# Retention re-ordered into steps of 512 tokens: key transposes placed later, x and the identity first in the load queue, output-projection weights loaded during the last head

**Profiler page.** The page is one execution under the profiler, slowest core; times in us unless marked ns, Lnnn a source line. Parts: engine busy times, 40 slices in busy tenths (PEclk is TensorE's granted clock), DMA queues, the critical chain, the costliest instruction groups (busy, mean ns, idle before and its releaser), DMA issues.

```text
span 2730.6 us, 37608 instructions; the slowest of 8 cores (2708.4 to 2730.6 us)
## 1 busy us (share of the span) xinstructions
PE 2166.2 (79%) x10152; PEld 942.6 (35%) x10152; DVE 1109.6 (41%) x1998; ACT 1162.3 (43%) x2193; POOL 1069.6 (39%) x1448
## 2 busy tenths in 40 slices
PE   1469797992899997586788986766677788898999
PEld 0234343441444443242233442322222223344444
DVE  3535353441212244045566241347756566313122
ACT  2324343451332123243767633434665676753111
POOL 1234444441032242697532225994442341203332
PEclk9689898996999998897899998886888899999999
DMA  7150402007635455631325276301121123227543
GB/s 159 54 66 21 62 20 45 18 26 148 147 53 112 100 85 129 140 47 16 47 31 93 32 172 166 47 8 24 16 32 16 16 47 63 31 49 226 84 73 87
DMA packets 134569, 191.83 MB, mean 70 GB/s; under 512 B 10592, under 2 KB 109792, under 8 KB 134112
## 3 DMA queue, kind: packets, MB, share of 16 engines
q0 software_dynamic: 97744, 96.77, 24.4%
q1 hardware_dynamic: 36624, 92.66, 10.3%
HBM read 246.85 MB, written 39.32 MB: 105 GB/s over the span
## 4 chain that ended last, share of the span: by engine, by line
PE 56%; issue 12%; POOL 9%; ACT 9%; DVE 8%; DMA 4%; SPq 1%; DVEq 0%; ACTq 0%; POOLq 0%
PE pf L878 13%; PE pf L890 13%; PE pf L815 7%; PE pf L866 4%; PE pf L794 4%; PE pf L937 2%; ACT nmask L1142 2%; PE pf L947 2%; PE pf L939 2%; DMA rwo<-ret_w_out 2%; PE pf L949 2%; PE pf L922 2%; POOL rt L1552 1%; POOL rt L1549 1%; PE pf L958 1%
## 5 line engine op out<-in xcount | busy, mean ns | idle before, releaser
L890 PE MATMUL pf<-wdn,uT 128*128 128x512 bf16 x2048 | 504.8, 401 | 6.0 <-POOL uT L1517 6.0
L878 PE MATMUL pf<-hT,wup 128*128 128x512 bf16 x2048 | 494.1, 395 | 0.5 <-ACT rl L1059 0.5
L1517 POOL TENSOR_TENSOR uT<-rl 128x512 bf16<-128x512 f32 x256 | 270.0, 1055 | 477.2 <-ACT rl L1059 475.5
L1283 DVE TENSOR_TENSOR xacc<-xacc,pf 128x512 f32<-128x512 f32 x256 | 175.4, 686 | 389.8 <-PE pf L890 389.5
L1059 ACT ACTIVATE rl<-pf 128x512 f32<-128x512 f32 x256 | 151.9, 593 | 346.9 <-PE pf L878 344.0
L890 PEld LDWEIGHTS pf<-wdn,uT 128*128 128x128 bf16 x2048 | 204.5, 102 | 269.3 <-issue 61.5
L878 PEld LDWEIGHTS pf<-hT,wup 128*128 128x128 bf16 x2048 | 202.8, 101 | 253.6 <-issue 39.1
L1164 ACT ACTIVATE ebuf<-pf 128x512 bf16<-128x512 f32 x272 | 157.6, 594 | 107.6 <-PE pf L939 104.1
L1447 POOL TENSOR_SCALAR nst<-nst 128x1 f32<-128x1 f32 x64 | 14.9, 233 | 393.0 <-ACT hb L993 392.2
L922 PE MATMUL pf<-kiT,qiT 64*128 64x512 bf16 (+3 forms) x320 | 105.6, 387 | 69.4 <-DVE score L1337 36.6
L1337 DVE SCALAR_TENSOR_TENSOR score<-pf,wall,score 128x512 f32<-128x512 f32 (+3 forms) x160 | 107.0, 669 | 130.9 <-ACT pf L1124 128.6
(11 more groups left out here) (169 smaller groups left out, 3376.8 us busy)
## 6 DMA issues: line engine op xcount, KB each, us to landing
wup<-mlp_w_up POOLq DMA_DIRECT2D x32, 1024.0 KB, 8.8
wdn<-mlp_w_down POOLq DMA_DIRECT2D x32, 1024.0 KB, 8.5
xacc<-xs SPq DMA_DIRECT2D x24, 512.0 KB, 11.0
xb<-x SPq DMA_DIRECT2D x16, 512.0 KB, 3.8
og<-ogs SPq DMA_DIRECT2D x64, 128.0 KB, 1.8
ogb<-og SPq DMA_DIRECT2D x16, 512.0 KB, 7.0
xs<-xacc SPq DMA_DIRECT2D x16, 512.0 KB, 3.7
win<-dsa_w_in POOLq DMA_DIRECT2D x8, 1024.0 KB, 11.6
```

Of the source, the lines that this page charges most:

```text
L878: ins = pe.matmul(out=bank[:], lhsT=wup[j // 4][:, k, j % 4 * 128:(j % 4 + 1) * 128], rhs=hTh[2 * l][half][:, k, tb * 512:(tb + 1) * 512], ...
L890: ins = pe.matmul(out=bank[:], lhsT=uT[:, j, tl * 128:(tl + 1) * 128], rhs=wdn[part][:, j, :], start=(j == 0), stop=(j == NJ - 1))
L1283: dve.tensor_tensor(out=xacc[:, tl, sl], in0=xacc[:, tl, sl], in1=pf[BANK[u]][:], op=ALU.add).then_inc(*dn_a.up())
L1517: pool.tensor_tensor(out=uT[:, j, tb * 512:(tb + 1) * 512], in0=r[:], in1=r[:], op=ALU.mult).then_inc(*up_q.up())
```

**Timings so far.**

| | before |
|---|---|
| time, median of 3 | 2747.51 us (2745.18 to 2749.69) |
| the profiled execution's own time, and its span | 2732.18 us, 2730.6 us |
| spans of the 8 cores | 2708.4 to 2730.6 us |
| mean granted TensorE clock | 0.907 to 0.909 on every core |
| TensorE busy, share of the span | 2166.2 us, 79% |
| VectorE, ScalarE, GpSimd busy | 41%, 43%, 39% |
| chain that ended last, by engine | PE 56%, issue 12%, POOL 9%, ACT 9%, DVE 8%, DMA 4% |
| TensorE busy in 0 to 25, 50 to 75, 75 to 100 us | 0.00, 11.04, 8.28 us of 25 |
| TensorE busy in 200 to 225 us | 24.04 us of 25 |
| granted clock in 75 to 100, 200 to 225 us | 0.59, 1.00 |

**Task.**

```python
def retention(h, w_in, out_gain, w_out, pos):      # 4 heads, DK 256, DV 512, chunks of 128 tokens
    q, k, v, g = split(h @ w_in)
    q = rope(q, pos);  k = rope(k, pos) * DK ** -0.5
    def step(state, qkv):                          # one chunk
        qb, kb, vb = qkv
        scores = (qb @ kb.T) * decay_mask
        o = scores @ vb + (qb * q_decay) @ state
        state = state * chunk_decay + (kb * k_decay).T @ vb
        return state, o
    _, o = lax.scan(step, state0, (qc, kc, vc))
    o = rmsnorm(o, out_gain)
    return (o * jax.nn.silu(g)) @ w_out

for layer i:
    x = x + mixer(rmsnorm(x, attn_norm[i]))        # i = 0: retention, i = 1: sparse attention
    x = x + square(relu(rmsnorm(x, mlp_norm[i]) @ w_up)) @ w_down
```

**Modification.** The list of units is built anew for retention. Head and block of 512 tokens make 16 steps; in each step the four chunks of that block run beside the projections of a later block (two to three steps ahead), and in the first steps beside the remaining norms and transposes of the input. A key transpose no longer follows its rotation directly: in head 0 it is put behind the first two units of its own block's chunks, later behind the next block's first four units of projection and rotation. The first four x tiles, the norm's gain and the identity are issued before positions and weights, with four x buffers in place of three, and the transposes wait for the identity alone. The output weights are loaded in the last head, at addresses that head 2 has left; the first two stored outputs and x tiles are read back during the last head too. Buffers get new addresses for that. The amount of computation stays the same.

```diff
--- before.py
+++ after.py
@@ -58,14 +58,18 @@
     if kind == "bi":
         return 1.0 + 0.13 * (u[1] + 1)
     return {"up": 1.7, "dn": 1.7, "oT": 1.5, "oM": 3.4, "nT": 0.5, "dt": 1.2, "dP": 1.8, "dR": 0.8, "dT": 0.4,
-            "v": 1.7, "g": 1.7, "s": 0.3, "st": 0.6, "o": 1.0, "qk": 1.7, "kt": 0.9, "bp": 4.0, "bf": 3.0, "L": 0.6, "P": 0.6, "ev": 1.5, "op": 2.2}.get(kind, 0.0)
-
-
-def merge(*streams, lead=1.0):
+            "v": 1.7, "g": 1.7, "s": 0.3, "st": 0.6, "o": 1.0, "qk": 1.3, "rope": 0.8, "kt": 0.9, "bp": 4.0, "bf": 3.0, "L": 0.6, "P": 0.6, "ev": 1.5, "op": 2.2}.get(kind, 0.0)
+
+
+def startup(u):
+    return {"n": 2.0, "rt": 0.2}.get(u[0], cost(u))
+
+
...
@@ -89,39 +93,70 @@
             u += [("qk", h, w, tb, 0), ("qk", h, w, tb, 1), ("rope", h, w, tb)]
         return u
 
-    def chunks(h):
-        def pre(c):
-            return [("v", h, c), ("g", h, c), ("s", h, c), ("st", h, c)]
-        u = pre(0)
-        for c in range(NT):
-            if c + 1 < NT:
-                u += pre(c + 1)
-            u.append(("o", h, c))
+    def chunks():
+
+        def pre(n):
+            h, c = divmod(n, NT)
+            u = [("v", h, c), ("g", h, c), ("s", h, c), ("st", h, c)]
+            if c == 2 and 1 <= h < RH - 1:
+                u.append(("lv", h + 1))
+            if (h, c) == (RH - 1, 2):
+                u.append(("lrw",))
+            if (h, c) == (RH - 1, 10):
+                u += [("lro",), ("og", 0), ("xo", 0), ("og", 1), ("xo", 1)]
+            return u
+        u = [[] for _ in range(4 * RH)]
+        for n in range(NT * RH):
+            if n == 0:
+                u[0] += pre(0)
+            if n + 1 < NT * RH:
+                u[(n + 1 if n in (3, 7, 11) else n) // 4] += pre(n + 1)
+            u[n // 4].append(("o",) + divmod(n, NT))
         return u
 
     def tables(tb):
         return [("rt", tb, f, i) for f in "sc" for i in range(1, 8)]
 
-    out, ready = [("rload",), ("lq", 0), ("lv", 0)], []
-    for t in range(NT + 2):
-        if t < NT:
-            out.append(("n", 0, t))
-            out += tables(t // 4)[t % 4 * 4:t % 4 * 4 + 4]
-        if t >= 2:
-            out.append(("nT", 0, t - 2))
-            if (t - 2) % 4 == 3:
-                ready += qk(0, (t - 2) // 4) + [("kt", 0, (t - 2) // 4)]
-        out += ready[:2]
-        ready = ready[2:]
-    out += [("lq", 1)] + ready
-    for h in range(RH):
-        loads = ([("lv", h + 1)] if h + 1 < RH else []) + ([("lq", h + 2)] if h + 2 < RH else [])
-        beside = []
-        if h + 1 < RH:
-            for tb in range(4):
-                beside += qk(h + 1, tb) + ([("kt", h + 1, tb - 1)] if tb else [])
-            beside.append(("kt", h + 1, 3))
-        out += loads + merge(chunks(h), beside)
+    out = [("rload",)]
+    norm = {t: [("n", 0, t)] + tables(t // 4)[t % 4 * 4:t % 4 * 4 + 4] for t in range(NT)}
+    for t in range(6):
+        out += norm[t][:1] + {0: [("pload",)], 1: [("lq", 0)], 2: [("cload",)], 3: [("lv", 0)]}.get(t, [])
+        out += norm[t][1:] + ([("nT", 0, t - 2)] if t >= 2 else [])
+    steps = [(h, tb) for h in range(RH) for tb in range(4)]
+    chunk = chunks()
+    made = 0
+
+    def make(upto):
+
+        nonlocal made
+        u = []
+        while made < min(upto, len(steps)):
+            h, tb = steps[made]
+            new = qk(h, tb)
+            if made >= 5:
+                new.insert(4, ("kt",) + steps[made - 1])
+            u += new
+            if tb == 3 and h + 2 < RH:
+                u.append(("lq", h + 2))
+            made += 1
+        return u
+
+    for s in range(-1, len(steps)):
+        rest = []
+        for t in range(4 * s + 10, min(4 * s + 14, NT + 2)):
+            if s < 3:
+                rest += (norm[t] if t < NT else []) + [("nT", 0, t - 2)]
+        if s == 2:
+            rest += [("lq", 1), ("lv", 1)]
+        work = chunk[s] if s >= 0 else []
+        if 0 <= s < 4:
+            out += work[:2] + [("kt",) + steps[s]]
+            work = work[2:]
+        if made < len(steps):
+            beside = make(s + (2 if s < 3 else 3))
+        else:
+            beside = [("kt",) + steps[-1]] if s == len(steps) - 2 else []
+        out += merge(work, beside, rest, price=startup if s < 3 else cost)
     return out
 
 
@@ -144,6 +179,12 @@
     for t in tiles:
         if t + 1 in tiles:
             u.append(("oT", t + 1))
+        if t + 2 < NT:
+            u.append(("og", t + 2))
+        if t + 1 in tiles and t >= HT + 1:
+            u.append(("xo", t + 1))
+        if t + 2 < HT + 2:
+            u.append(("xo", t + 2))
         u += [("oM", t, 0), ("oM", t, 1)]
     return with_norm(u, 1, {("oM", t, 1): t for t in tiles})
 
@@ -247,7 +288,7 @@
 
 PHASES = [
     work_retention(),
-    [("lro",)] + [("lm", 0, i) for i in range(4)] + work_ret_out(0),
+    [("lm", 0, i) for i in range(4)] + work_ret_out(0),
     merge(work_mlp(0, 0), work_ret_out(1) + work_tables() + [("wl", 0, c) for c in (3, 4, 2)]),
     merge(work_mlp(0, 1), work_project(0) + work_attend(0) + [("wl", 1, c) for c in (3, 4, 2)], lead=1.1),
     merge(work_mlp(1, 0), work_project(1) + work_attend(1)),
...
-    wv = [sb("wv%d" % i, 81.5 + 8 * i, [KT, RDV], BF16) for i in range(2)]
+    wv = [sb("wv%d" % i, (144.5, 89.5)[i], [KT, RDV], BF16) for i in range(2)]
     wg = [sb("wg%d" % i, 97.5 + 8 * i, [KT, RDV], BF16) for i in range(2)]
-    qT2 = [sb("qT2%d" % i, 113.5 + 8 * i, [2, S], BF16) for i in range(2)]
-    kT2 = [sb("kT2%d" % i, 129.5 + 8 * i, [2, S], BF16) for i in range(2)]
...
+    qT2 = [sb("qT2%d" % i, (120.5, 81.5)[i], [2, S], BF16) for i in range(2)]
+    kT2 = [sb("kT2%d" % i, (128.5, 152.5)[i], [2, S], BF16) for i in range(2)]
+    ktm = [sb("ktm%d" % i, (136.5, 196.5)[i], [NT, RDK], BF16) for i in range(2)]
+    Tst = sb("Tst", 160.5, [2, RDV], F32)
...
+    rkf = sb("rkf", 200.5, [512], F32)
+    xb0 = [sb("xb0%d" % i, (69.5, 77.5, 89.5, 93.5)[i], [D], F32) for i in range(4)]
...
     xacc = sb("xacc", 4.5, [HT, D], F32)
@@ -416,15 +457,15 @@
...
     rwo = sb("rwo", 120.5, [2 * KT, D], BF16)
-    ogb = [sb("ogb%d" % i, 152.5 + 4 * i, [RH * RDV], BF16) for i in range(2)]
+    ogb = [sb("ogb%d" % i, 168.5 + 4 * i, [RH * RDV], BF16) for i in range(2)]
     ogT = [sb("ogT%d" % i, 160.5 + 4 * i, [2 * KT, 128], BF16) for i in range(2)]
-    xr = [sb("xr%d" % i, 168.5 + 4 * i, [D], F32) for i in range(2)]
+    xr = [sb("xr%d" % i, 152.5 + 4 * i, [D], F32) for i in range(2)]
...
-    x0in = slots("x0in", 3, tiles)
-    cin = mark("cin", ["all"], 16 * 9)
+    x0in = slots("x0in", 4, tiles)
+    idin = mark("idin", ["all"], 16)
+    cin = mark("cin", ["all"], 16 * 8)
...
@@ -637,10 +679,14 @@
         for u in ORDER:
             kind = u[0]
             if kind == "rload":
+                sp.dma_start(out=xb0[0][:], in_=rows(dram["x"], 0)).then_inc(*x0in[0].up())
+                sp.dma_start(out=gain[0][:], in_=dram["attn_norm"][0].partition_broadcast(128)).then_inc(gin[0].sem, 16)
+                sp.dma_start(out=ident[:], in_=K["ident"]).then_inc(idin.sem, 16)
+                for t in range(1, 4):
+                    sp.dma_start(out=xb0[t][:], in_=rows(dram["x"], t)).then_inc(*x0in[t].up())
                 sp.dma_start(out=posi[:], in_=dram["positions"].partition_broadcast(128)).then_inc(posin.sem, 16)
                 sp.dma_start(out=inv[:], in_=K["inv128"]).then_inc(posin.sem, 16)
-                sp.dma_start(out=gain[0][:], in_=dram["attn_norm"][0].partition_broadcast(128)).then_inc(gin[0].sem, 16)
-                sp.dma_start(out=ident[:], in_=K["ident"]).then_inc(cin.sem, 16)
+            elif kind == "cload":
...
             elif kind == "n" and u[1] == 0:
-                t = u[2]
-                if t >= 3:
-                    sp.wait_ge(*nhb.at(0, t - 3))
-                sp.dma_start(out=xb0[t % 3][:], in_=rows(dram["x"], t)).then_inc(*x0in[t % 3].up())
+                t = u[2] + 4
+                if t < NT:
+                    sp.wait_ge(*nhb.at(0, t - 4))
+                    sp.dma_start(out=xb0[t % 4][:], in_=rows(dram["x"], t)).then_inc(*x0in[t % 4].up())
...
             elif kind == "lro":
-                sp.wait_ge(*o_g.at(RH - 1, NT - 1))
-                sp.wait_ge(*o_st[0].at(RH - 1, NT - 2))
-                sp.wait_ge(*o_st[1].at(RH - 1, NT - 1))
+                sp.wait_ge(*ro_a.at(*ropes[-1], 1))
                 sp.dma_start(out=gain[1][:], in_=dram["mlp_norm"][0].partition_broadcast(128)).then_inc(gin[1].sem, 16)
-            elif kind == "oT":
+            elif kind == "og":
+                t = u[1]
+                sp.wait_ge(*o_st[t % 2].at(RH - 1, t))
+                if t >= 2:
+                    sp.wait_ge(*tpd.at("oT", t - 2, 1))
+                sp.dma_start(out=ogb[t % 2][:], in_=rows(og, t)).then_inc(*ogin[t % 2].up())
+            elif kind == "xo":
                 t = u[1]
                 if t >= 2:
-                    sp.wait_ge(*tpd.at("oT", t - 2, 1))
                     sp.wait_ge(*xain[t % 2].at(t - 2))
```

(58 more changed lines are left out.)

**After the run.** Faster: a run takes 4.3% less time than it did.

| | before | after |
|---|---|---|
| time, median of 4 runs | 2746.35 us (2729.75 to 2749.69) | 2625.56 us (2612.62 to 2654.58) |
| ratio, 95% interval | | 0.9574 [0.9522, 0.9627] |
| profiled execution's own time | 2732.18 us | 2612.62 us |
| spans of the 8 cores | 2708.4 to 2730.6 us | 2596.1 to 2611.0 us |
| last matmul of retention ended (slowest core) | 629.3 us | 558.9 us |

All of the gain lies ahead of the output projection: 70.4 us in retention and 47.4 us in the pause behind it. What comes later moved as a whole. Ratios leave out executions in which cores ran at a lower granted clock (after the change, that of 2654.58 us), and where too few others were left, the profiled execution alone is given.

What follows compares the result with a forecast made beforehand. The prediction took TensorE's order of work and waits as the bound where the change acts: 2747.5 - 75 - 45 = 2627.5 us, a few less for the clock, so 2625 us, between 2580 and 2672.

Steps and rivals of the forecast that it cites:

- The stage is bound by TensorE's waits, not by an engine's total: Retention stage: TensorE's order of work and what it waits for set the time; four large groups of waits total 150.6 us.
- a few us: Whole kernel: a small extra saving for the low clock between pauses, taking the forecast from 2627.5 to 2625 us.
- x first saves 25 us: Startup: with x, gain and identity ahead of the weights, the first transpose comes at about 12 us, not 37.3.
- Holding the key transposes back saves 30 of their 42 us: Retention: holding each key transpose behind later work takes 30 us from the 42.0 us TensorE waits in front of them.
- The two waits on rotation and on the transposed block give 20 of 63.8 us: Retention: waits of 36.6 us for the rotation to return banks and 27.2 us for the transposed block together lose 20.
- Sum for retention, 75 us: Retention: all forecast savings on the four groups of waits together; half of the 150.6 us stays, because in-order queues are shared.
- The pause at the end loses 45 of 50.7 us: End of retention: loading stored outputs and output weights during the last head removes about 45 us of TensorE's wait, 629.3 to 680.0.
- Chunks between norms and tables could stretch the startup by 125 us: Startup: strongest counter-case, chunk work on in-order VectorE and ScalarE queues adds some 125 us, time about 2755; slower given 0.03.

**Why the prediction was right.**

The main cause of the measured outcome, 2746.35 to 2625.56 us, is that TensorE's waits ahead of the output projection went, by three parts. At the first output projection, which came 120.3 us earlier (679.7 to 559.4, medians of the cores), undoing the order of work alone cost 57.0 us, undoing the early output weights alone 34.0, and undoing the order of the loads alone 18.8. Behind that point nothing changed: 2050.6 and 2048.8 us to the end.

That is 109.8 of 120.3, but parts undone one at a time need not add up. In retention, which ended 72.9 us earlier (median of the cores), the order of work and of the loads cost 75.8 together. The pause behind it became 47.4 us shorter, of which the late weights brought back 34.0. Much of what is missing there is the weights' own load, which took 46.8 us with the outputs being read back beside it and 37.8 us with the first of the read-back done before; a kernel with the read-back alone put back was not run.

- **The stage is bound by TensorE's waits, not by an engine's total.** Right. TensorE's waits in retention fell from 164.0 to 105.5 us with the same matmuls. The rest of the 70.4 us, which the prediction booked as "a few us" for the clock, was larger: TensorE's busy time for the same matmuls fell by 11.9 us, from 465.0 to 453.1, at a granted clock of 0.95 in place of 0.91. With the old order of work and the early x it was still 464.6 us at 0.91.
- **x first saves 25 us.** The first transpose came as forecast (11.1 us, forecast 12), but the term was mis-sized: TensorE's waits for normalised tiles fell by 17.5 us, the first projection came 17.3 us earlier, and with the loads in their old order the output projection started only 18.8 us later. The positions had been first in the queue and usable at 7.5 us; behind x they were usable at 18.2 us, and VectorE (7.3 us) and ScalarE (12.7 us), which do their work in order, stood for them with later tiles ready. With the conversion of the positions moved behind the second tile's norm, VectorE no longer stood in the second tile's way, but ScalarE still stood 11.5 us in the third's, and the output projection did not move. What was gained at the first tile was paid back in part at the next input of the same chain.
- **Holding the key transposes back saves 30 of their 42 us.** The wait did fall by 28.2 us, but for head 0 the cause was wrong. There it fell from 28.6 to 12.3 us. With the transposes put back directly behind the rotation in head 0 alone, the waits in front of all key transposes were 27.7 us and the output projection started 1.5 us earlier than after the change: in the startup TensorE exchanges this wait for waits on scores and states. The other 12.0 us (13.5 to 1.5) are the last transpose of heads 1, 2 and 3, the only later ones that stood directly behind their rotation in the kernel before; what these three are worth alone was not tried. That the place of the later ones matters is shown: with all sixteen direct 71.6 us were lost, about 6 for each of the twelve later ones. But there the kernel before already had three of four one block later.
- **The two waits on rotation and on the transposed block give 20 of 63.8 us.** Too low: they fell by 33.6, to 30.2. Against it stand 21.5 us of new waits for the chunks' results, 15.9 of them in head 0, which the prediction named as a reason and gave no number. In head 2, where the startup is long over, the wait on the rotation fell from 11.6 to 1.7 us.
- **Sum for retention, 75 us:** 70.4 measured, and so close by luck. Against the forecast terms the x gave 7.5 us less and the key transposes 1.8 less, the rotation and the transposed block 13.6 more; the other waits, the new ones above all, took 20.8 that no term held, and the clock gave 11.9 in place of a few.
- **The pause at the end loses 45 of 50.7 us.** Right, and the mechanism too: 3.3 us are left. The MLP weights that now load beside the output projection stopped it nowhere. By its two labels (24.9 us for the read-back, 22.1 for the weights) the pause looked like two halves; with the weights late and the read-back early TensorE still stood 36.7 us for the weights, so they, 46.8 us on the chain, were the longer branch all the time, made longer by the read-back beside them.
- **Chunks between norms and tables could stretch the startup by 125 us.** It did not happen: at the start of head 1 the new order was 35.7 us ahead of the old one with the same loads. (2625 and 125 make 2750 us, where the prediction had about 2755.)

The order of work is one part that the runs open only half. Heads 1 and 2 take 112.6 and 110.4 us in place of 128.5 and 129.9 with it. In head 2, with the same 526 matmuls, TensorE's waits fell from 17.1 to 5.4 us, nearly all of them on the rotation and on one key transpose, and the matmuls took 104.8 us in place of 112.5 at a granted clock of 1.00 in place of 0.92. Whether the new prices of projection and rotation, the distance of two to three blocks or the steps of 512 tokens do this was not tried alone.

**What to carry to other kernels.**

Price a wait by what stands next on the same queue, not by its label. In the startup, where other waits were due behind it, a wait of 14 us came and went without moving the end; in the steady part each wait of about 5 us cost about 6, with the clock that it took along. When a load is moved to the front of a queue, look at what it pushes back, and whether the same chain needs that next. Where a pause is labelled with two loads, follow each load from its start to its landing: the labels go by who came last, and the load that lands last sets the end of the pause.

**What the runs showed of the hardware.**

One 4 MB load of weights took 46.8 us with four read-backs of outputs and four of x issued in its time, 37.8 us with two of each, and 32.5 us with none; a load that is off the path can still lengthen the one that is on it. And pauses have a price at TensorE twice over: a pause of 4.6 us was followed by eight matmuls in 3.33 us in place of 1.89. Over the retention stage, 58.5 us fewer waits came with 11.9 us less busy time for the same matmuls.
